# Another order of the SBUF ring slots for the dense layer's weight blocks

## The chip, the cores and the metric

The kernel runs on one core of a Trainium2 chip. The metric is the device time of one execution in microseconds (us). The kernel before was timed three times: median 1481.14 us, from 1480.87 to 1481.7. The profiled execution is the one of 1480.87 us.

The core has five engines that run on their own and meet through semaphores: TensorE (PE, matmuls; "PEld" is its weight load), VectorE (DVE), ScalarE (ACT), GpSimd (POOL) and SyncE (SP), which issues most of the DMAs.

## The reference

The reference is a two-layer decoder trunk over 256 rows of width 1024, all in float32:

```python
D_MODEL, SEQ, D_FF, N_EXPERTS, TOP_K = 1024, 256, 3584, 8, 2

# layer 0
h = h + gated_deltanet(rms_norm(h, a_norm[0]), ...)
hn = rms_norm(h, ffn_norm[0])
h = h + (silu(hn @ dense_w_gate) * (hn @ dense_w_up)) @ dense_w_down
# layer 1
k_sh, v_sh = shared_kv(h, ...)
h = h + sliding_window_attention(rms_norm(h, b_norm[0]), k_sh, v_sh, ...)
hn = rms_norm(h, ffn_norm[1])
for e in range(N_EXPERTS):
    y = y + gates[..., e:e + 1] * swiglu(hn, w_gate[e], w_up[e], w_down[e])
h = h + y
```

The change touches where weights lie in on-chip memory from the dense SwiGLU of layer 0 onward. What is computed stays the same.

## The kernel before

**Stages.** The DeltaNet layer runs up to about 190 us of the span, the dense SwiGLU from there to about 390 us, the attention to about 500 us, and the eight experts take the rest.

**Precision.** Each product of two float32 matrices is made from three fp32r matmuls: both factors are split into a high part (written by ACT as fp32r) and a low part (the raw word minus the high part, written by DVE). `dense_high` (L2058 in `L`-numbers of the profile) makes the high part of a weight block in one of four buffers. `dense_low` (L2710) writes the low part over the raw words in the ring slot. So the raw block lies in its slot until PE has used it.

**The ring.** The array `ring` has 7 slots of 2 MB each (128 partitions x 16 KB), each with a semaphore `slot_full` that counts its loads. The dense layer's weights are cut into `NB` = 54 blocks of 1 MB, numbered in the order in which PE uses them. Blocks 2n and 2n+1 share one slot and are called pair n here. `block_place` gives the slot: pair 26 lies in slot 0, every other pair n in `DSLOTS[n % 6]`, so six slots rotate. The static units after the dense layer (the K/V, query and output weights) and the experts' units take slots by `RING` through `slot_of`.

**The kinds of block.** "w" blocks are 512 rows x 512 columns of the gate or up matrix, "d" blocks are 256 rows of the down matrix, "t" blocks are sums of quarters of a weight matrix. Slices 3 to 6 of gate and up are computed with seven block products instead of eight, and these products need the sums: four per group ("quad"). Two of these (t,0 and t,2) are built by POOL's DMAs in a DRAM buffer `weight_sums` (`sums_start`, `sums_add`, the second with an accumulating DMA), and loaded like any other block. The other two (t,1 and t,3) are not loaded; DVE adds them from blocks in the ring: `second_sum` (L2849) and `fourth_sum` (L2856). For the first quad, whose blocks are 14 to 20, `second_sum` reads blocks 14 and 18 and writes the place of block 15. `fourth_sum` reads 15 and 17 and writes the place of 20.

The blocks around the change are, in order: 0-3 gate and up of slice 0; 4-7 gate of slices 1 and 2; 8, 9 down of slice 0; 10-13 up of slices 1 and 2; 14 to 20 the first quad (14 w, 15 t not loaded, 16 t, 17 w, 18 t, 19 w, 20 t not loaded); 21, 22 down of slice 1; 23 to 29 the second quad.

**What orders the work.** All order is written out by hand, each engine in its own program:

- SP issues the loads in block order (`dense_loads`). Blocks up to 11 wait for fixed points of the DeltaNet layer. Blocks from 12 on wait until `d_used`, which PE raises by one after each block's last matmul, has reached `block_before(m) + 1`: the block that held the same half slot before has been used.
- `block_landed` waits for `slot_full` at `block_uses`, which counts the loads of the whole pair: a consumer of either block of a pair waits for both.
- ACT and DVE go through m = 4, 5, ... in order. At step m, ACT makes the high part of block m once `d_used` is at `m - 3`, DVE its low part after that. Other steps are hung in between. In DVE's program `second_sum(0)` stands at step 13 before `dense_low(13)`, `fourth_sum(0)` at step 15, and behind it two products gate x up (`plain_hidden`, L2840), before `dense_low(15)`.
- After block 12, PE transposes a piece of the hidden rows (`hidden_turns`, L919), which needs the first of these products (`pr_ready`), and then waits for the low part of block 13.
- POOL issues the accumulating sums of the second pair of quads when `d_used` is at 10 (L798, L800, gate) and 12 (L798, L800, up), and behind them a 0.5 MB DMA of zeros (L847).

Of the kernel before, what the change touches and what calls it, by code (L numbers as in the profile page):

```python
# [55 lines left out]
FRONT = 2  # L56
A_TAPS = [4, 5, 6]
IN_R = [2, 3] + list(range(6, 16))
RING = [3, 6, 5, 1, 2, 4, 0]
FILLS = [("p", f) for f in range(4, 13)] + [("s", 0), ("p", 13), ("p", 14), ("p", 15)]  # L60
U_KV = U_FF
U_Q, U_O = U_KV + 1, U_KV + 3
# [8 lines left out]
QUADS = 2 * len(MIXED)  # L71
TSUMS = 2
SUMS = 8
DSLOTS = [1, 2, 4, 3, 6, 5]


def quad_pair(qd):
# [9 lines left out]
def dense_blocks():  # L87

    out = [("w", kind, 0, half) for kind in ("gate", "up") for half in range(2)]
    for p in range(1, PAIRS + 1):  # L90
        j = 2 * p - 1
        for kind in ("gate", "up"):
            if p in PLAIN:
                out += [("w", kind, j + sl, half) for sl in range(2) for half in range(2)]
            else:
                qd = 2 * MIXED.index(p) + (kind == "up")
                out += [("w", kind, j, 0), ("t", qd, 1), ("t", qd, 0), ("w", kind, j, 1), ("t", qd, 2),
                        ("w", kind, j + 1, 1), ("t", qd, 3)]
            if kind == "gate":
                out += [("d", max(0, 2 * p - 3), half) for half in range(2)]  # L100
            elif p > 1:
                out += [("d", 2 * p - 2, half) for half in range(2)]
    return out + [("d", j, half) for j in (NSL - 2, NSL - 1) for half in range(2)]


BLOCKS = dense_blocks()
NB = len(BLOCKS)


def pair_at(p, kind):  # L110
# [38 lines left out]
def block_loaded(m):  # L149

    return BLOCKS[m][0] != "t" or BLOCKS[m][2] % 2 == 0


def block_place(m):

    n = m // 2
    if n == NB // 2 - 1:
        return 0, m % 2
    return DSLOTS[n % 6], m % 2


def block_uses(m):

    s = block_place(m)[0]
    return uses_before(s) + sum(block_place(i)[0] == s and block_loaded(i) for i in range(m - m % 2 + 2))


def block_before(m):

    b = max((i for i in range(m) if block_place(i) == block_place(m)), default=-1)  # L170
    return b if b < 0 or block_loaded(b) else b - b % 2 + 1
# [12 lines left out]
def slot_of(n):  # L184

    if n == U_O + 1:
        return slot_of(U_KV)
    return (n % FRONT if n < U_OUT else 5 * (n - U_OUT)) if n < U_FF else RING[(n - U_FF) % SLOTS]

# [6 lines left out]
def uses(n):  # L196

    s = slot_of(n)
    blocks = sum(block_place(m)[0] == s and block_loaded(m) for m in range(NB)) if n >= U_KV else 0
    return sum(slot_of(m) == s for m in range(n + 1)) + blocks  # L200
# [93 lines left out]
def build(nc, x, a_norm, a_w_in, a_conv, a_log_decay, a_dt_bias, a_out_norm, a_w_out, kv_norm, kv_w,  # L294
# [6 lines left out]
    with ExitStack() as ctx:  # L301
# [3 lines left out]
        def sem(name):  # L305
# [6 lines left out]
        BS = TT * D  # L312
# [7 lines left out]
        ring_r = [nc.alloc_sbuf_tensor_at(f"ring_r{i}", [P, 2 * BS], F32R, offset=ring_at + 8 * BS * i)  # L320
                  for i in range(SLOTS)]
# [296 lines left out]
        def half_low(m, base):  # L618
# [3 lines left out]
        A_UNIT = {"kv": U_KV, "q": U_Q, "o": U_O}  # L622
        A_HIGH = {("kv", 0): [bufs_r[CBUF_R + 2], bufs_r[HS_R]],
                  ("q", 0): [ring_r[0][:, i * BS:(i + 1) * BS] for i in range(2)],
                  ("q", 1): [ring_r[RING[5]][:, i * BS:(i + 1) * BS] for i in range(2)],
                  ("o", 0): [ring_r[RING[4]][:, i * BS:(i + 1) * BS] for i in range(2)],
                  ("o", 1): [ring_r[RING[1]][:, i * BS:(i + 1) * BS] for i in range(2)]}

        def split_of(kind, n, half):

            return NB + SPLITS.index((kind, n, half)) + 1

# [47 lines left out]
        def load(eng, kind, src, s):  # L680
            dst = slot_r(s) if kind == "r" else slot_c(s)
            eng.dma_start(dst, src).then_inc(slot_full[s], 16)
# [5 lines left out]
        def _(sp):  # L688
            units = static_units()

            def dense_loads():
                for m in range(NB):
                    if not block_loaded(m):
                        continue
                    if m < 4:
                        sp.wait_ge(proj_mm, 16)
                    elif m < 6:
                        sp.wait_ge(vn_mm, 2)
                    elif m < 8:
                        sp.wait_ge(o_mm, 4)  # L700
                    elif m < 12:
                        sp.wait_ge(wo_mm, 4)
                    elif m < NB - 2:
                        sp.wait_ge(d_used, block_before(m) + 1)
                    else:
                        sp.wait_ge(d_used, quad_at(QUADS - 1) + 6)
                    if BLOCKS[m][0] == "t":
                        sp.wait_ge(sums_done, 16 * SUMS * (BLOCKS[m][1] // 2 + 1))
                    sp.dma_start(block_dst(m), block_src(m)).then_inc(slot_full[block_place(m)[0]], 16)
# [3 lines left out]
            for n, (kind, src) in enumerate(units):  # L713
# [14 lines left out]
                elif n >= U_KV:  # L728
                    sp.wait_ge(d_used, NB - 12 + 2 * (n - U_KV) + 2)
                load(sp, kind, src, slot_of(n))  # L730
# [2589 lines left out]
```

## Time and profile before

| | before |
|---|---|
| median of 3 runs | 1481.14 us |
| profiled execution | 1480.87 us |
| its span, first to last instruction | 1479.1 us |
| PE busy | 1467.2 us (99%) |
| DVE busy | 1249.3 us (84%) |
| ACT busy | 976.7 us (66%) |
| POOL busy | 142.9 us (10%) |
| DMA, mean over the span | 315 GB/s |
| dense layer, blocks 0 to 53 | about 192 to 400 us |

The span is the time between the first and the last instruction; 1.8 us of the execution lie around it. Busy shares are of the span. Since PE is busy nearly all the time, a time in which PE waits comes straight on top of the total, and an engine's idle time anywhere else is free until PE waits for it.

### The profile page before, as it was taken

Reading aid. Unit: us, or ns where it says so; the run is one execution under the profiler, and the core shown is the slowest. Engines: PE = TensorE matmul, PEld = TensorE weight load, DVE = VectorE, ACT = ScalarE, POOL = GpSimd, SP = SyncE. Lnnn points to the kernel's source line nnn. Section 1 sums busy time; section 2 is a strip of 40 time slices with the busy share of each in tenths; the row PEclk is TensorE's granted clock in tenths of the full one; section 3 lists DMA queues with packets and bytes.
Section 4 is the critical chain, followed back from the end, with each engine's and each line's share of the span. In section 5 each row is a group of like instructions: output and inputs, shape, how many; then the busy total and the mean of one; then the engine's idle time right before and its main releaser. Section 6 shows DMA issues by size and latency. Waiting matters only on the chain.

```text
span 1479.1 us, 20251 instructions
## 1 busy us (share of the span) xinstructions
PE 1467.2 (99%) x7852; PEld 1225.3 (83%) x7852; DVE 1249.3 (84%) x1097; ACT 976.7 (66%) x873; POOL 142.9 (10%) x97
## 2 busy tenths in 40 slices
PE   9999999999999999999999999999999999999998
PEld 7999978888887788888888888888888888888886
DVE  5977776799789698989889889898898898988985
ACT  4555544566565577776777776687776777777773
POOL 0481100101031000000000000000000000000000
PEclk9999999999999999999999999999999999999999
DMA  8359965976636299999999999999999999999990
GB/s 285 115 188 243 325 243 165 306 256 228 236 106 227 96 400 391 396 383 393 397 383 393 391 354 397 387 373 379 383 378 373 385 388 359 393 384 358 394 357 30
DMA packets 195560, 466.58 MB, mean 315 GB/s; under 512 B 6059, under 2 KB 6351, under 8 KB 195498
## 3 DMA queue, kind: packets, MB, share of 16 engines
q1 hardware_dynamic: 184656, 434.31, 78.8%
q0 software_dynamic: 10352, 30.98, 8.2%
q8 instruction: 43, 0.70, 0.2%
q10 hardware_dynamic: 490, 0.42, 0.1%
q14 instruction: 19, 0.16, 0.0%
HBM read 458.86 MB, written 24.67 MB: 327 GB/s over the span
## 4 chain that ended last, share of the span: by engine, by line
PE 95%; DVE 3%; DMA 1%; issue 0%; ACT 0%; POOL 0%; SPq 0%; DVEq 0%; ACTq 0%
PE bank L1783 14%; PE bank L1785 14%; PE bank L1784 14%; PE bank L1768 7%; PE bank L1770 7%; PE bank L1769 7%; PE bank L919 4%; PE bank L1006 2%; PE bank L1010 2%; PE bank L1336 2%; PE bank L1338 2%; PE bank L1337 2%; PE bank L1011 2%; PE bank L1012 2%; PE bank L1350 1%; PE bank L1352 1%
## 5 line engine op out<-in xcount | busy, mean ns | idle before, releaser
L3088 DVE TENSOR_TENSOR ring_r<-ring,buf_r 128x2048 fp32r<-128x2048 f32 x336 | 751.2, 2284 | 27.8 <-ACT buf_r L2277 27.8
L2277 ACT ACTIVATE buf_r<-ring 128x2048 fp32r<-128x2048 f32 x336 | 629.1, 1914 | 51.1 <-PE bank L1770 43.1
L1783 PE MATMUL bank<-ring_r,buf_r 128*128 128x512 f32 x896 | 354.5, 396 | 0.3 <-DVE buf_r L3208 0.3
L1785 PE MATMUL bank<-buf_r,buf_r 128*128 128x512 f32 x896 | 349.6, 390 | 0.0
L1784 PE MATMUL bank<-buf_r,buf_r 128*128 128x512 f32 x896 | 348.9, 389 | 0.0
L1785 PEld LDWEIGHTS bank<-buf_r,buf_r 128*128 128x128 f32 x896 | 168.0, 188 | 36.0
L1784 PEld LDWEIGHTS bank<-buf_r,buf_r 128*128 128x128 f32 x896 | 168.5, 188 | 33.5
L1783 PEld LDWEIGHTS bank<-ring_r,buf_r 128*128 128x128 f32 x896 | 168.3, 188 | 33.6 <-DVE buf_r L3208 0.4
L1768 PE MATMUL bank<-ring_r,buf_r 128*128 128x512 f32 x440 | 172.6, 392 | 0.1
L1770 PE MATMUL bank<-buf_r,buf_r 128*128 128x512 f32 x440 | 171.3, 389 | 0.0
L1769 PE MATMUL bank<-buf_r,buf_r 128*128 128x512 f32 x440 | 171.3, 389 | 0.0
L2302 ACT ACTIVATE buf_r<-bank 128x512 fp32r<-128x512 f32 x56 | 33.5, 599 | 178.1 <-PE bank L919 165.1
L2710 DVE TENSOR_TENSOR ring_r<-ring,buf_r 128x2048 fp32r<-128x2048 f32 x54 | 124.4, 2316 | 25.8 <-ACT buf_r L2058 25.6
L2058 ACT ACTIVATE buf_r<-ring 128x2048 fp32r<-128x2048 f32 x54 | 103.0, 1914 | 43.7 <-PE bank L1432 13.3
L1770 PEld LDWEIGHTS bank<-buf_r,buf_r 128*128 128x128 f32 x440 | 82.6, 188 | 17.3
L1768 PEld LDWEIGHTS bank<-ring_r,buf_r 128*128 128x128 f32 x440 | 82.6, 188 | 17.1 <-issue 0.5
L1769 PEld LDWEIGHTS bank<-buf_r,buf_r 128*128 128x128 f32 x440 | 82.6, 188 | 16.7
L3216 DVE TENSOR_TENSOR xbuf<-xbuf,bank 128x512 f32<-128x512 f32 x56 | 38.2, 682 | 38.3 <-PE bank L1785 38.2
L900 POOL DMA_INDIRECT hs<-normed_rows,rowid x7 | 21.6, 3084 | 469.7 <-DVE rowid L3195 469.7
L3221 DVE TENSOR_TENSOR buf_r<-bank,buf_r 128x512 fp32r<-128x512 f32 x56 | 38.4, 686 | 31.4 <-ACT buf_r L2302 31.4
L1010 PE MATMUL bank<-buf_r,ring_r 128*128 128x256 f32 x192 | 56.3, 293 | 0.1
L1011 PE MATMUL bank<-buf_r,ring_r 128*128 128x256 f32 x192 | 54.3, 283 | 0.0
(411 smaller groups left out, 2011.1 us busy)
## 6 DMA issues: line engine op xcount, KB each, us to landing
ring<-in_moe_w_gate SPq DMA_DIRECT2D x56, 2048.0 KB, 10.6
ring<-in_moe_w_up SPq DMA_DIRECT2D x56, 2048.0 KB, 11.0
ring<-in_moe_w_down SPq DMA_DIRECT2D x56, 2048.0 KB, 10.8
ring<-in_a_w_in SPq DMA_DIRECT2D x8, 2048.0 KB, 9.9
ring<-in_dense_w_down SPq DMA_DIRECT2D x14, 1024.0 KB, 6.3
ring<-in_dense_w_gate SPq DMA_DIRECT2D x12, 1024.0 KB, 7.5
ring<-in_dense_w_up SPq DMA_DIRECT2D x12, 1024.0 KB, 9.5
weight_sums<-in_dense_w_gate POOLq DMA_DIRECT2D x8, 1024.0 KB, 10.4
```

Source lines behind the costliest of these rows:

```text
L1010: pe.matmul(o, low, PXH[:, k, :], start=k == 0, stop=False)
L1011: pe.matmul(o, high, PXL[f >= N_Z][:, k, :], start=False, stop=False)
L1768: pe.matmul(o, hh, low[:, c], start=j == 0 and i == 0, stop=False)
L1769: pe.matmul(o, hl, high[:, c], start=False, stop=False)
L1770: ins = pe.matmul(o, hh, high[:, c], start=False, stop=j == NSL - 1 and i == 3)
L1783: pe.matmul(o, xh, low[:, c], start=k == 0, stop=False)
L1784: pe.matmul(o, xl, high[:, c], start=False, stop=False)
L1785: ins = pe.matmul(o, xh, high[:, c], start=False, stop=k == KT - 1)
L2058: act.activation(block_high(m), block_words(m), ACT.Copy).then_inc(d_wh, 1)
L2277: act.activation(HB[m % NHB], half_words(m, U_MOE), ACT.Copy).then_inc(m_wh, 1)
L2710: dve.tensor_tensor(block_low(m), block_words(m), block_high(m), ALU.subtract).then_inc(d_wl, 1)
L3088: dve.tensor_tensor(half_low(m, U_MOE), half_words(m, U_MOE), HB[m % NHB], ALU.subtract).then_inc(m_wl, 1)
```

## The change

The change exchanges the order of the slots. `RING` becomes `[1, 2, 4, 3, 6, 5, 0]`, and `DSLOTS`, which keeps its values, is now written as its first six entries. Pairs 0 to 5 stay where they were. From pair 6 on the rotation is turned by `SHORT` = (54 // 2 - 1 - 5) % 6 = 3: pair n lies in `DSLOTS[(n - 3) % 6]`. With these values pair 25, the last in rotation, ends at the last entry of the rotation. Three buffers of the attention's weights are named by slot number, since their place in `RING` has changed.

```diff
-RING = [3, 6, 5, 1, 2, 4, 0]
+RING = [1, 2, 4, 3, 6, 5, 0]
...
-DSLOTS = [1, 2, 4, 3, 6, 5]
+DSLOTS = RING[:6]
...
+SHORT = (NB // 2 - 1 - 5) % 6
...
 def block_place(m):
     n = m // 2
     if n == NB // 2 - 1:
         return 0, m % 2
-    return DSLOTS[n % 6], m % 2
+    return DSLOTS[n if n < 6 else (n - SHORT) % 6], m % 2
...
-                  ("q", 1): [ring_r[RING[5]][:, i * BS:(i + 1) * BS] for i in range(2)],
-                  ("o", 0): [ring_r[RING[4]][:, i * BS:(i + 1) * BS] for i in range(2)],
-                  ("o", 1): [ring_r[RING[1]][:, i * BS:(i + 1) * BS] for i in range(2)]}
+                  ("q", 1): [ring_r[5][:, i * BS:(i + 1) * BS] for i in range(2)],
+                  ("o", 0): [ring_r[6][:, i * BS:(i + 1) * BS] for i in range(2)],
+                  ("o", 1): [ring_r[2][:, i * BS:(i + 1) * BS] for i in range(2)]}
```

Slots and waits that follow from it, worked out from the functions above (the wait is SP's, on `d_used`, before the load of the block):

| pair | blocks | slot before | slot now | SP waits for, before | now |
|---|---|---|---|---|---|
| 6 | 12, 13 | 1 | 3 | 1, 2 | 7, 8 |
| 7 | 14 | 2 | 6 | 3 | 9 |
| 8 | 16, 17 | 4 | 5 | 5, 6 | 11, 12 |
| 9 | 18, 19 | 3 | 1 | 7, 8 | 1, 2 |
| 10 | 21 | 6 | 2 | 10 | 4 |
| 11 | 22, 23 | 5 | 4 | 11, 12 | 5, 6 |
| 12 | 25 | 1 | 3 | 14 | 14 |
| 13 | 26, 27 | 2 | 6 | 15, 16 | 15, 16 |

From pair 12 on, and for all later units, slot s before is slot p(s) now, with 3 to 1, 6 to 2, 5 to 4, 1 to 3, 2 to 6, 4 to 5, and each waits for the same count as before.

The instructions of every engine keep their order; only slots, the semaphores that belong to them, and the counts waited for change. In DVE's program, around steps 12 to 15 of the dense layer, the rows before are (`ring_r1_50` is slot 1 seen as fp32r, `buf_r` are the high parts, `slot_full3` is slot 3's semaphore):

```order
L2710 TENSOR_TENSOR ring_r1_50<-ring,buf_r2_58 128x2048 [waits d_wh]
L2787 TENSOR_TENSOR ring_r0_49<-ring,ring_r0_49 128x2048 [waits dx_high]
L2849 TENSOR_TENSOR ring<-ring 128x2048 [waits d_used,slot_full3,slot_full2]
L2710 TENSOR_TENSOR ring_r1_50<-ring,buf_r3_59 128x2048 [waits d_wh,v_seq]
L2710 TENSOR_TENSOR ring_r2_51<-ring,buf_r5_61 128x2048 [waits d_wh]
L2856 TENSOR_TENSOR ring<-ring 128x2048 [waits d_used,slot_full4]
L2840 TENSOR_TENSOR xbuf<-xbuf,bank7 128x512 [waits sg_ready,f_mm]
```

and now, one line number later in the file:

```order
L2711 TENSOR_TENSOR ring_r3_52<-ring,buf_r2_58 128x2048 [waits d_wh]
L2788 TENSOR_TENSOR ring_r0_49<-ring,ring_r0_49 128x2048 [waits dx_high]
L2850 TENSOR_TENSOR ring<-ring 128x2048 [waits d_used,slot_full1,slot_full6]
L2711 TENSOR_TENSOR ring_r3_52<-ring,buf_r3_59 128x2048 [waits d_wh,v_seq]
L2711 TENSOR_TENSOR ring_r6_55<-ring,buf_r5_61 128x2048 [waits d_wh]
L2857 TENSOR_TENSOR ring<-ring 128x2048 [waits d_used,slot_full5]
L2841 TENSOR_TENSOR xbuf<-xbuf,bank7 128x512 [waits sg_ready,f_mm]
```

The rows are the low part of block 12, the low part of the mixed rows, `second_sum(0)`, the low parts of 13 and 14, `fourth_sum(0)` and the first gate x up product. `second_sum(0)` waits for pair 9 (slot 3 before, slot 1 now) and pair 7 (slot 2, now 6).

In PE's program the same place, the end of block 12 and the beginning of block 13, reads before:

```order
L1432 MATMUL bank7<-buf_r2_58,buf_r4_60 128x512
L919 MATMUL bank5<-cst,xbuf 128x128 [waits pr_ready,ht_ready]
L919 MATMUL bank5<-cst,xbuf 128x128 x3
L1430 MATMUL bank6<-ring_r1_50,buf_r4_60 128x512 [waits d_wl]
L1431 MATMUL bank6<-buf_r3_59,buf_r1_57 128x512
```

and now:

```order
L1433 MATMUL bank7<-buf_r2_58,buf_r4_60 128x512
L920 MATMUL bank5<-cst,xbuf 128x128 [waits pr_ready,ht_ready]
L920 MATMUL bank5<-cst,xbuf 128x128 x3
L1431 MATMUL bank6<-ring_r3_52,buf_r4_60 128x512 [waits d_wl]
L1432 MATMUL bank6<-buf_r3_59,buf_r1_57 128x512
```

Nothing has moved there but the slot that is read.

## Rows read from the trace of the kernel before

**Rows 1.** The page: busy time of each engine, share of the span, instructions.

```profile
PE 1467.2 (99%) x7852; PEld 1225.3 (83%) x7852; DVE 1249.3 (84%) x1097; ACT 976.7 (66%) x873; POOL 142.9 (10%) x97
```

**Rows 2.** Windows, core 0: busy time and instructions per engine, granted clock, DMA share, GB/s.

```profile
200.00:250.00 50.00, 49.70 (x223) 40.79 (x222) 30.00 (x23) 25.88 (x27) 0.00 (x0) 1.00 0.54 194
262.00:286.00 24.00, 24.00 (x112) 19.55 (x112) 17.70 (x15) 14.37 (x13) 5.00 (x6) 1.00 1.09 273
```

**Rows 3.** Timeline of SP's DMA issues, 205 to 283 us.

```profile
start us, us, engine line op out<-in xcount [idle before <-releaser]
208.70 3.09 SPq L709 DMA_DIRECT2D ring<-in_dense_w_up  x2
228.71 0.37 SPq L709 DMA_DIRECT2D ring<-in_dense_w_gate  x1
239.59 0.37 SPq L709 DMA_DIRECT2D ring<-in_dense_w_gate  x1
250.47 5.81 SPq L709 DMA_DIRECT2D ring<-in_dense_w_down  x2
261.35 0.37 SPq L709 DMA_DIRECT2D ring<-in_dense_w_up  x1
```

**Rows 4.** Timeline of DVE, 246 to 264 us.

```profile
247.04 2.29 DVE L2710 TENSOR_TENSOR ring_r<-ring,buf_r 128x2048 fp32r<-128x2048 f32 x1 [2.72 <-ACT buf_r L2058]
251.45 2.29 DVE L2849 TENSOR_TENSOR ring<-ring 128x2048 f32<-128x2048 f32 x1
253.77 2.29 DVE L2710 TENSOR_TENSOR ring_r<-ring,buf_r 128x2048 fp32r<-128x2048 f32 x1
257.92 2.29 DVE L2710 TENSOR_TENSOR ring_r<-ring,buf_r 128x2048 fp32r<-128x2048 f32 x1 [1.86 <-ACT buf_r L2058]
260.13 2.28 DVE L2856 TENSOR_TENSOR ring<-ring 128x2048 f32<-128x2048 f32 x1
262.33 1.28 DVE L2840 TENSOR_TENSOR xbuf<-xbuf,bank 128x512 f32<-128x512 f32 x2
```

**Rows 5.** Timeline of PE at the end of block 12, and of block 13.

```profile
266.37 0.39 PE L1432 MATMUL bank<-buf_r,buf_r 128*128 128x512 f32 x1
266.60 0.60 PE L919 MATMUL bank<-cst,xbuf 128*128 128x128 f32 x4
266.95 0.48 PE L1430 MATMUL bank<-ring_r,buf_r 128*128 128x512 f32 x1
272.62 0.50 PE L1350 MATMUL bank<-ring_r,buf_r 128*128 128x512 f32 x1
```

**Rows 6.** Timeline of ACT: high parts of blocks 12 and 14.

```profile
245.09 1.92 ACT L2058 ACTIVATE buf_r<-ring 128x2048 fp32r<-128x2048 f32 x1 [1.30 <-PE bank L1338]
255.97 1.92 ACT L2058 ACTIVATE buf_r<-ring 128x2048 fp32r<-128x2048 f32 x1 [3.52 <-PE bank L1432]
```

**Rows 7.** DMA issues at 239.6, 228.7, 255.9, 261.4 and 262 us: KB, us to landing.

```profile
ring<-in_dense_w_gate SPq DMA_DIRECT2D x1, 1024.0 KB, 4.9
ring<-in_dense_w_gate SPq DMA_DIRECT2D x1, 1024.0 KB, 7.6
ring<-in_dense_w_down SPq DMA_DIRECT2D x1, 1024.0 KB, 10.3
ring<-in_dense_w_up SPq DMA_DIRECT2D x1, 1024.0 KB, 12.9
weight_sums<-in_dense_w_up POOLq DMA_DIRECT2D x2, 1024.0 KB, 20.1
```

**Rows 8.** DMA queues by window: 266 to 272; 250 to 259; 250 to 300; 286 to 290.

```profile
q0 software_dynamic: 390, 0.77, 68.7%
q1 hardware_dynamic: 394, 0.81, 40.0%
...
q0 software_dynamic: 422, 0.86, 52.2%
...
q0 software_dynamic: 2368, 4.77, 48.3%
...
q1 hardware_dynamic: 787, 1.57, 101.5%
```

**Rows 9.** DMA queues from 282 to 286 us.

```profile
q0 software_dynamic: 247, 0.69, 56.6%
q1 hardware_dynamic: 369, 0.72, 48.8%
```

## The prediction, made before the changed kernel ran

> **What bounds the kernel now.** I read the page's busy shares first: PE is busy for 1467.2 us [rows 1] of a span of 1479.1, which leaves it 11.9 us of idle time in all. So PE sets the end, and only what makes PE wait, or takes a wait away, moves the time. Next, the busy time by windows over the dense layer, where the first differing block lies: 49.70 of 50 us from 200 to 250, and all 24 us from 262 to 286 [rows 2]. The dense layer has no wait to win back. Then SP's timeline, to date the counts of `d_used`, since SP issues a load as soon as the count it waits for is there. The reader is to see in [rows 3] that block 12 goes out at 208.70 (count 1), 19 at 239.59 (count 8), 21 and 22 at 250.47 and 255.91 (counts 10 and 11; the row of two ends 5.81 us on, and an issue takes 0.37), and 23 at 261.35 (count 12). One block of the plain kind takes PE 5.4 us, as the steps between counts 10, 11 and 12 show. Last, DVE, PE and ACT at the place where these loads are consumed, and the DMA queues, for what a load costs there.
>
> **What the change does to the loads.** From pair 12 on every slot has a new name and every wait its old count; the same holds for attention and experts. I cost all of that at nothing: no instruction, byte or condition differs. If the place in SBUF had a price of its own, it would show in the experts' DVE and ACT durations. I see no row with a slot-dependent duration and leave it out on both sides.
>
> What differs is pairs 6 to 11. Pairs 6, 7 and 8 now wait for the block three pairs earlier, not six, so 12 and 13 are issued at counts 7 and 8, 14 at 9, 16 at 11, 17 at 12. Pairs 9 to 11 wait for counts that are long there, but they stand behind block 17 in SP's one queue. So:
>
> - Block 12 goes from 208.7 to about 234.1 (count 7; one block time before 239.59), 13 to 239.6, 14 to about 245.0, 16 to 255.9, 17 to 261.35.
> - Blocks 18, 19, 21, 22 and 23 follow at 261.7 to 263.4, half a microsecond apart. Blocks 18 and 19 are thus 27 and 22 us later than before; 23 is 2 us later.
>
> **Blocks 12, 13 and 14: covered.** ACT's high part of block 12 started at 245.09, released by PE [rows 6], and waits for both blocks of its pair. Block 13, issued at 239.59 like 19 before it, lands 4.9 us later [rows 7], at 244.5. If it needed 7.6 us, the next landing up in [rows 7], the low part of 12 would be 2.1 us later than 247.04 [rows 4], and PE starts block 12 at about 261.1. So this costs nothing; the cover is 12 us. Block 14, issued at 245.0, is wanted by ACT at 255.97 [rows 6]: nothing either.
>
> **Blocks 18 and 19: the wait.** `second_sum(0)` on DVE needs pair 9 in the ring, and it stands before the low part of block 13. It ran at 251.45 [rows 4]. Now its data are asked for at 262 only. Behind it on DVE stand, in order: low part of 13, low part of 14, `fourth_sum`, and the gate x up product of the first half slice. PE needs the last of these for its transposes right behind block 12, which it began at 266.60 [rows 5]. So PE stands from 266.6 until the product is there.
>
> From the landing of block 19 to that product DVE needs: `second_sum` 2.32 (253.77 - 251.45), the low parts 2.21 each (260.13 - 257.92), `fourth_sum` 2.20 (262.33 - 260.13), and one product of the two that take 1.28 together, 0.69: 9.63 us [rows 4]. Nothing hides it: ACT's high parts of 13 and 14 and the landing of 17 are earlier. I add 0.15 us for the hand-over to PE.
>
> **When does block 19 land?** At about 262 POOL issues its two accumulating sums, at the same count 12 as SP's block 17; they needed 20.1 us to land [rows 7]. In this crowd the single load of 261.35 took 12.9 us, against 4.9 alone. From 266 to 272, with both queues backed up, POOL's queue q0 moved 0.77 MB and SP's q1 0.81 MB, in 390 and 394 packets [rows 8]. That is 0.135 MB/us for q1, so 7.8 us for one block of 1.05 MB.
>
> Now four blocks in a row go through that. Block 16, issued at the time of the row with 10.3 us to landing, starts to flow at about 259.4 (266.2 less 1 us of completion, less 1.05 MB at the quicker rate of its 4 KB rows) and is through at 267.2; 17 at 275.0; 18 at 282.8.
>
> How long does q0 last? It moved 4.77 MB from 250 to 300 us, 0.86 of them by 259 [rows 8]. Of the other 3.91 the last 0.52 are the zeros. 3.39 MB at 0.77/6 = 0.128 MB/us last until 285.5, the zeros at 0.69/4 = 0.17 MB/us [rows 9] until 288.5. In that time q1 moves 0.36 MB of block 19 until 285.5 and 0.18 x 3 = 0.54 MB until 288.5. The last 0.15 MB go at the free rate, 1.57/4 = 0.39 MB/us [rows 8], in 0.4 us. With 1 us of completion block 19 lands at about 289.8; I take 289.6.
>
> PE resumes at 289.6 + 9.63 + 0.15 = 299.4. Against 266.6 this is 32.8 us.
>
> The DMA page of the Trainium skill (DMA: Bandwidth & Descriptors, Queues, rings and completion order) says that each DMA engine takes turns between the queues with work, a packet at a time. The equal packet counts above agree. By that rule the crowd holds the ring's loads to half the packets for as long as POOL's sums last, which is the sum just made.
>
> **The clock.** The granted clock is 1.00 in each window of [rows 2], the higher level of 2.4 GHz, and PE never rests there. The stall is the first long rest, and no row here shows what follows one. A clock above the full one does not exist in the rows, so it gains nothing. The cost lies between nothing and the whole of block 13, 266.95 to 272.62 [rows 5], taken twice: 5.7 us. I take 1.8, nearer to nothing, as nothing in the rows shows a lower level.
>
> TensorE: Matmul & The Clock Gate (the Trainium skill, Part 1) says that an idle array falls to 1.2 GHz and regains 2.4 GHz after work has resumed. That rule speaks for a positive cost. No run so far shows it here.
>
> **Behind block 13.** Nothing more is lost, I expect. DVE has the second product and the low part of 15 done 3.5 us after the first product, and PE needs that only after block 13 and 14. From step 17 on DVE waits for `d_used` 14, as before. Loads from block 25 on keep their distance to PE and meet no crowd, so their 12 to 14 us become 5. That frees nothing on PE, which did not wait there.
>
> **Sum.** 32.8 + 1.8 = 34.6 us on the profiled execution's 1480.87: 1515.5 us. The profiled execution is 0.3 us under the median of the runs shown, which I leave out of account.
>
> **The rivals.**
>
> 1. *The crowd doesn't hold the loads up.* If q1 got the free rate, block 17 would land at 261.35 + 4.9 = 266.3, and 18 and 19 after 2.7 us each (1.05 MB at 0.39), at 271.7. PE would resume at 271.7 + 9.78 = 281.5: 14.9 us, with 1.8 for the clock 16.7, 1497.6 us. For it: I know q1's share only with one or two loads queued, and POOL's DMAs might begin later when SP's burst goes first. Against it: 12.9 us for the single load of 261.35, and the equal packets. Chance 0.10.
> 2. *PE waits for the low part of 13 alone.* If the first product got done before the stall, PE would resume 4.53 us after the landing and not 9.63: 5.1 us less, 1510.4 us. Against it stands DVE's order, where the product is behind `fourth_sum`. Chance 0.04.
> 3. *The wait drags on.* The deep backlog could give q1 the slow 0.135 MB/us for all of block 19 (291.6, 2 us more), a second load could stand in the way (block 17's pair is also wanted at step 16), and the slower clock could last over blocks 13 to 16, some 14 us of PE work more: up to 1532 us. Chance 0.10.
> 4. *It is a renaming only, not slower.* The mechanism would be pair 9's load arriving before DVE's chain is due. The price is then zero, 1480.9 us, and POOL's accumulating sums, no longer slowed by the loads of 18 and 19, can give nothing since PE does not wait for them. It decides at a landing of block 19 by 266.6 - 9.8 = 256.8 us. SP cannot issue it before count 12, at 261.35. I give it 0.03, for a mistake in my reading of the counts.
>
> **How the numbers follow.** My forecast, 1508 to 1521 with 1515.5 in the middle, has 0.73. With rival 1 in part and rival 3 in part, the range is 1497 to 1523, and leaves out about 0.15. A change under 0.2% (3 us) could not be told from none. Only rival 4 is not slower: within 0.2% 0.02, faster 0.01, slower 0.97.
>
> **What would show it.** In PE's waits one wait of 30 to 35 us, in PE's L920 behind block 12, put down to DVE L2841; it would be 14 to 16 us by rival 1, on PE's L1431 and for DVE L2711 by rival 2. DVE idle before L2850 from about 251.5 to 289.6, released by a DMA. SP's issues of 18 to 23 in a bunch from 261.35. ACT's and DVE's counts and durations in the experts as before, and the distance from block 14 to the end as before. The forecast is wrong if PE's idle time in the dense layer grows by under 25 us, or if a second wait of several microseconds appears there or later.

## The result: slower by 36 us, and where they are in the profile

| | before | after |
|---|---|---|
| median | 1481.05 us (4 runs, 1480.87 to 1481.7) | 1517.05 us (4 runs, 1516.46 to 1517.25) |
| ratio, with its 95% interval | | 1.0242 (1.0224 to 1.026) |
| profiled execution | 1480.87 us | 1517.15 us |
| its span | 1479.1 us | 1515.3 us |

The forecast was 1515.5 us in a range of 1497 to 1523. The time lies 1.5 us above the 1515.5. Busy times are nearly those of [rows 1]; PE has 2.2 us more. The page of the changed kernel: the busy time of each engine, and two lines of the 40 slices, the busy tenths of PE and the granted clock.

```profile
PE 1469.4 (97%) x7852; PEld 1227.3 (81%) x7852; DVE 1249.1 (82%) x1097; ACT 976.5 (64%) x873; POOL 142.3 (9%) x97
PE   9999999199999999999999999999999999999998
PEclk9999999599999999999999999999999999999999
```

One slice, from 265 to 303 us, holds the hole. The same work is done in a longer span. PE's waits, with total, number and longest one, and DVE's:

```profile
PE bank L1431 <- DVE xbuf L2841: 33.5, 1, 33.5
PE bank L926 <- DVE zbuf L2415: 1.5, 1, 1.5
PE bank L1707 <- ACT buf_r L2359: 0.8, 1, 0.8
...
DVE ring L2850 <- DMA ring<-in_dense_w_gate: 36.3, 1, 36.3
```

So there is one wait of 33.5 us on PE, for the first gate x up product on DVE, and one of 36.3 us on DVE, in `second_sum`, for the load of block 19. DVE's timeline answers to [rows 4]: the same instructions, the gap in another place.

```profile
246.74 2.29 DVE L2711 TENSOR_TENSOR ring_r<-ring,buf_r 128x2048 fp32r<-128x2048 f32 x1 [2.72 <-ACT buf_r L2059]
287.52 2.29 DVE L2850 TENSOR_TENSOR ring<-ring 128x2048 f32<-128x2048 f32 x1 [36.29 <-DMA ring<-in_dense_w_gate]
289.85 4.49 DVE L2711 TENSOR_TENSOR ring_r<-ring,buf_r 128x2048 fp32r<-128x2048 f32 x2
294.26 2.29 DVE L2857 TENSOR_TENSOR ring<-ring 128x2048 f32<-128x2048 f32 x1
296.46 1.28 DVE L2841 TENSOR_TENSOR xbuf<-xbuf,bank 128x512 f32<-128x512 f32 x2
```

From the start of `second_sum` to the end of the first product are 9.6 us (296.46 + 0.64 - 287.52). SP's issues, against [rows 3]: 12 and 13 in the first row, then 14, 16, 17, 18 and 19.

```profile
233.84 5.81 SPq L710 DMA_DIRECT2D ring<-in_dense_w_up  x2
244.72 0.37 SPq L710 DMA_DIRECT2D ring<-in_dense_w_gate  x1
255.60 0.37 SPq L710 DMA_DIRECT2D ring<-weight_sums  x1
261.04 0.37 SPq L710 DMA_DIRECT2D ring<-in_dense_w_gate  x1
261.51 0.45 SPq L710 DMA_DIRECT2D ring<-weight_sums  x1
262.01 3.25 SPq L710 DMA_DIRECT2D ring<-in_dense_w_gate  x1
```

Their landings, in KB and us from issue: blocks 16, 17, 18 and 19, against [rows 7].

```profile
ring<-weight_sums SPq DMA_DIRECT2D x1, 1024.0 KB, 12.9
...
ring<-in_dense_w_gate SPq DMA_DIRECT2D x1, 1024.0 KB, 15.5
...
ring<-weight_sums SPq DMA_DIRECT2D x1, 1024.0 KB, 22.9
...
ring<-in_dense_w_gate SPq DMA_DIRECT2D x1, 1024.0 KB, 25.4
```

They land at 268.5, 276.5, 284.4 and 287.4: two steps of 8 us in the crowd, the last of 3 us with POOL's DMAs running out. The queues from 266 to 272 us, and POOL's queue from 250 to 259 (packets, MB, share), against [rows 8]:

```profile
q0 software_dynamic: 389, 0.79, 70.4%
q1 hardware_dynamic: 390, 0.77, 38.5%
...
q0 software_dynamic: 609, 1.21, 78.4%
```

The packets are again equal. But by 259 us q0 had moved 1.21 MB and not 0.86, since SP's queue had moved nothing beside it in that time (1.05 MB before, the load of 21 above all). Last, PE at the end of its wait and at the start of block 14, and the windows (granted clock is the third number from the end), against [rows 5] and [rows 2]. The first line is from the chain of work that ended last, and gives the first matmul after the wait:

```profile
297.20 0.80 PE bank L1431
298.64 0.63 PE L1431 MATMUL bank<-ring_r,buf_r 128*128 128x512 f32 x1
299.07 0.63 PE L1432 MATMUL bank<-buf_r,buf_r 128*128 128x512 f32 x1
302.48 0.67 PE L920 MATMUL bank<-cst,xbuf 128*128 128x128 f32 x4
302.90 0.48 PE L1431 MATMUL bank<-ring_r,buf_r 128*128 128x512 f32 x1
308.56 0.50 PE L1351 MATMUL bank<-ring_r,buf_r 128*128 128x512 f32 x1
...
266.00:296.00 30.00, 0.00 (x0) 0.00 (x0) 8.44 (x4) 1.91 (x1) 0.00 (x0) 0.54 0.99 301
302.00:304.00 2.00, 2.00 (x11) 1.57 (x10) 0.18 (x1) 0.81 (x2) 0.00 (x0) 0.85 0.00 0
304.00:308.00 4.00, 4.00 (x19) 3.30 (x18) 2.89 (x3) 1.58 (x1) 0.00 (x0) 1.00 0.00 0
```

In front of the transposes at 302.48 stand twelve matmuls of block 12, from 297.20 on. PE had thus stopped in the middle of block 12, before its second half (12 matmuls for the second row tile), and not behind it. The first of them starts 0.1 us behind the product's end at 297.10. After it they start 0.427 us apart, where the same twelve took 0.227 each before. There, this half began at

```profile
263.88 0.39 PE L1430 MATMUL bank<-ring_r,buf_r 128*128 128x512 f32 x1
```

The books, in this trace: the new trace runs 0.3 us early here (SP's 261.04 against 261.35), so PE was due at 263.57 and went on at 297.20: 33.6 us. From there to block 14 took 11.36 us (308.56 - 297.20), before 8.74 (272.62 - 263.88): 2.6 us more. Where the clock stays up (e8 and e9 below) the same stretch takes 8.87 and 8.89 us, so 2.5 of the 2.6 are the clock. Together 36.2 us, and the spans differ by 36.2. From block 14 to the end it is 1206.7 us, before 1206.5: elsewhere nothing is lost or won beyond 0.3 us.

### The profile page after: what moved, and what is told of

Same layout as the page of the kernel before. It is cut to its first block, busy times and chain, and to the rows that moved or that the text cites. A ratio compares the mean times of both kernels' runs of the same rounds, so it can differ in the third digit from the quotient of the medians.

```text
span 1515.3 us, 20257 instructions
## 1 busy us (share of the span) xinstructions
PE 1469.4 (97%) x7852; PEld 1227.3 (81%) x7852; DVE 1249.1 (82%) x1097; ACT 976.5 (64%) x873; POOL 142.3 (9%) x97
## 4 chain that ended last, share of the span: by engine, by line
PE 93%; DVE 3%; DMA 2%; ACT 1%; issue 1%; ACTq 0%; POOL 0%; SPq 0%; DVEq 0%; POOLq 0%
PE bank L1784 14%; PE bank L1786 13%; PE bank L1785 13%; PE bank L1769 7%; PE bank L1771 7%; PE bank L1770 7%; PE bank L920 4%; PE bank L1007 2%; DMA ring<-in_dense_w_gate 2%; PE bank L1011 2%; PE bank L1337 2%; PE bank L1339 2%; PE bank L1338 2%; PE bank L1012 2%; PE bank L1013 2%; PE bank L1351 1%
## 5 line engine op out<-in xcount | busy, mean ns | idle before, releaser
L3089 DVE TENSOR_TENSOR ring_r<-ring,buf_r 128x2048 fp32r<-128x2048 f32 x336 | 751.2, 2284 | 28.0 <-ACT buf_r L2278 28.0
L2278 ACT ACTIVATE buf_r<-ring 128x2048 fp32r<-128x2048 f32 x336 | 629.3, 1914 | 51.5 <-PE bank L1771 43.4
L1784 PE MATMUL bank<-ring_r,buf_r 128*128 128x512 f32 x896 | 354.7, 396 | 0.3 <-DVE buf_r L3209 0.3
L1785 PEld LDWEIGHTS bank<-buf_r,buf_r 128*128 128x128 f32 x896 | 168.6, 188 | 33.5
L1784 PEld LDWEIGHTS bank<-ring_r,buf_r 128*128 128x128 f32 x896 | 168.3, 188 | 33.5 <-DVE buf_r L3209 0.4
L1769 PE MATMUL bank<-ring_r,buf_r 128*128 128x512 f32 x440 | 172.9, 393 | 0.1
L2059 ACT ACTIVATE buf_r<-ring 128x2048 fp32r<-128x2048 f32 x54 | 103.1, 1914 | 76.7 <-DVE ring_r L2711 37.5
L2303 ACT ACTIVATE buf_r<-bank 128x512 fp32r<-128x512 f32 x56 | 33.5, 599 | 177.9 <-PE bank L920 164.8
L2711 DVE TENSOR_TENSOR ring_r<-ring,buf_r 128x2048 fp32r<-128x2048 f32 x54 | 124.4, 2313 | 25.8 <-ACT buf_r L2059 25.6
L1431 PE MATMUL bank<-ring_r,buf_r 128*128 128x512 f32 x64 | 26.2, 410 | 33.5 <-DVE xbuf L2841 33.5
L1011 PE MATMUL bank<-buf_r,ring_r 128*128 128x256 f32 x192 | 56.4, 294 | 0.1
## 6 DMA issues: line engine op xcount, KB each, us to landing
ring<-in_moe_w_gate SPq DMA_DIRECT2D x56, 2048.0 KB, 10.4
```

The lines of the kernel that those rows point to most:

```text
L1011: pe.matmul(o, low, PXH[:, k, :], start=k == 0, stop=False)
L1769: pe.matmul(o, hh, low[:, c], start=j == 0 and i == 0, stop=False)
L1784: pe.matmul(o, xh, low[:, c], start=k == 0, stop=False)
L1785: pe.matmul(o, xl, high[:, c], start=False, stop=False)
L2059: act.activation(block_high(m), block_words(m), ACT.Copy).then_inc(d_wh, 1)
L2278: act.activation(HB[m % NHB], half_words(m, U_MOE), ACT.Copy).then_inc(m_wh, 1)
```

## The experiments

All times are set against runs of the kernel before on the same chip: 1481.07 us for e1 to e4, 1480.95 for e5 to e8, 1480.83 for e9 and e10. The theory at the start: PE waits for what stands behind `second_sum` on DVE, and `second_sum` for block 19, which is late since it stands behind block 17 in SP's order and shares the DMA engines with POOL's sums.

| run | what | median us | above before | PE's long wait |
|---|---|---|---|---|
| change | | 1517.05 | 36.0 | 33.5 |
| e1_sp_first | loads of pairs 9 to 11 first | 1499.65 | 18.6 | 15.7 |
| e2_pool_late | POOL's sums at count 14 | 1506.13 | 25.1 | 17.8 |
| e3_before_pool_late | the same in before | 1486.07 | 5.0 | 2.6, in the second quad |
| e4_dve_order | DVE's order | 1504.82 | 23.8 | 20.4, before block 14 |
| e5_short5 | turned by 5 | 1482.22 | 1.3 | 1.4 |
| e6_short4 | turned by 4 | 1506.0 | 25.1 | 22.6 |
| e7_short2 | turned by 2 | 1520.34 | 39.4 | 37.6 |
| e8_warm | 36 filling matmuls | 1516.24 | 35.3 | 2.7 left |
| e9_warm38 | 38 filling matmuls | 1514.67 | 33.8 | 1.0 left |
| e10_sp_first_pool_late | e1 and e2 | 1494.54 | 13.7 | 5.4 |

### SP's order: a second wait comes to light

```diff
-                for m in range(NB):
+                order = list(range(12)) + list(range(18, 24)) + list(range(12, 18)) + list(range(24, NB))
+                for m in order:
```

> The change with its slots as they are, but SP issues the loads of blocks 18, 19, 21, 22 and 23 ahead of those of 12 to 17 (their places are free at counts 1 to 6). Theory (blocks 18 and 19 stand behind block 17 in SP's queue, and that alone costs the time): they go out from about 208 us, land before 230, second_sum runs at about 251, no long wait on TensorE, and the time is that of the kernel before, 1481 us (within 2). Rival (another slot in SBUF has a price of its own, or the shorter distance of pairs 6, 7 and 8): part of the 36 us stays, more than 3 us above 1481.

Measured: 1499.65 us, 18.6 over before, where the theory said 0. DVE's timeline:

```profile
251.25 2.28 DVE L2851 TENSOR_TENSOR ring<-ring 128x2048 f32<-128x2048 f32 x1
253.56 2.29 DVE L2712 TENSOR_TENSOR ring_r<-ring,buf_r 128x2048 fp32r<-128x2048 f32 x1
276.62 2.29 DVE L2858 TENSOR_TENSOR ring<-ring 128x2048 f32<-128x2048 f32 x1 [16.61 <-DMA ring<-in_dense_w_gate]
278.82 1.28 DVE L2842 TENSOR_TENSOR xbuf<-xbuf,bank 128x512 f32<-128x512 f32 x2
```

`second_sum` is back at 251.25, as the theory wanted. But the next sum, `fourth_sum`, now waits for block 17, issued at 261.14 as in the change. That block's load is late by its own count, 12 instead of 6, and its landing at 276.6 had been hidden behind the one of 19. The theory was right on block 19 and wrong in "that alone". The amended one: the first product is ready at the later of (landing of 19 + 9.6 us) and (landing of 17 + 2.9 us). The second gives 279.5 here, against 263.6: 15.9 us, and 15.7 were seen.

The rival that names of slots have a price is not needed for any of it. Slots are those of the change here, and the whole of the 18.6 us is this wait (15.7) and the slower stretch behind it (2.7 in this trace). The other half of the rival is what came true: the shorter distance of block 17, in pair 8, keeps these 18.6 us.

### POOL's sums out of the way

```diff
-                pool.wait_ge(d_used, pair_at(1, "up") + 2 * (qd - 2))
+                pool.wait_ge(d_used, pair_at(1, "up") + 4)
```

> The change, with POOL's two accumulating sums of the second pair of quads (and the zeros behind them) held back until d_used is at 14, which is after the stall. Theory (POOL's DMAs halve the rate of SP's loads): block 16 then lands 5 us after 255.6, 17 at 266, 18 and 19 2.7 us later each, 19 at 271.4 and not 287.4, so 16 us less than the change: 1501 us. Rival (a burst of loads is slow by itself, whatever POOL does): block 19 still lands after 280 us, time above 1510.

> The kernel before, with the same POOL DMAs held back to count 14. Both theories: no wait on TensorE appears or goes, 1481 us within 2; the load of block 23 takes 5 us and not 12.9. If it is slower, the sums come too late for the second pair of quads, and the run before it has to be read with that.

The edit moves the sums of both quads, four DMAs, those of count 10 too. Measured: 1506.13 and 1486.07 us. The first is 5 us above its theory and 4 below its rival. Holding the sums back costs the kernel before 5.0 us, which I had put at nothing, so the two are read against each other: the turn costs 20.1 us without the crowd, 36.0 with it. The crowd is 16 us of the loss, as forecast. The trace says the same without that difference: PE's long wait is 17.8 us and not 33.5. In e2, block 19 had landed at 272.2, so a burst of loads is not slow by itself:

```profile
272.25 2.29 DVE L2850 TENSOR_TENSOR ring<-ring 128x2048 f32<-128x2048 f32 x1 [20.64 <-DMA ring<-in_dense_w_gate]
```

Part of the 5.0 us of e3 is the clock. PE's wait there is 2.6 us, in the second quad, where the loads now meet the sums. The windows around it:

```profile
298.00:300.00 2.00, 0.52 (x3) 0.10 (x1) 1.97 (x2) 0.00 (x0) 0.00 (x0) 1.00 1.08 264
300.00:302.00 2.00, 0.92 (x4) 0.79 (x5) 2.00 (x3) 0.34 (x1) 0.00 (x0) 1.00 1.10 264
302.00:304.00 2.00, 2.00 (x7) 1.53 (x6) 2.00 (x2) 2.00 (x2) 0.00 (x0) 0.52 1.11 270
304.00:306.00 2.00, 2.00 (x8) 1.56 (x7) 2.00 (x2) 2.00 (x3) 0.00 (x0) 0.63 1.07 301
```

After a rest of 2.6 us PE has the lower level, 1.2 GHz, for most of 4 us, although it is at work again. So a wait of 2.6 us and a second one of 0.4 cost 5.0 in all. The same kind of rest does not always do this. In e2, PE waits 3.0 us at that place, up to 322.46, and the clock stays at 1.00:

```profile
320.00:322.00 2.00, 0.00 (x0) 0.00 (x0) 1.97 (x2) 0.00 (x0) 0.00 (x0) 1.00 1.11 270
322.00:324.00 2.00, 1.54 (x7) 1.28 (x8) 2.00 (x4) 0.96 (x2) 0.00 (x0) 1.00 1.10 261
324.00:326.00 2.00, 2.00 (x11) 1.65 (x10) 2.00 (x2) 2.00 (x3) 0.00 (x0) 1.00 1.09 296
```

The rests of 2.5 us in e10 and of 2.7 us in the profiled execution of e8 left it at 1.00 as well. What decides between these cases stays open.

### DVE's order

```diff
-                    act.wait_ge(d_wl, m - 4 if BLOCKS[m][2] == 3 else m - 1)
+                    act.wait_ge(d_wl, m - 4 if BLOCKS[m][2] == 3 else m if m == quad_at(0) + 1 else m - 1)
...
-                    if m == s - 1:
+                    if m == s - 1 and qd > 0:
                         second_sum(qd)
-                    if m == s + 1:
+                    if m == s + 1 and qd > 0:
                         fourth_sum(qd)
...
-                        if m == pair_at(p, "up") + 5 + i // 2 * 2:
+                        if m == pair_at(p, "up") + 4 + i // 2:
                             plain_hidden(p, i // 2, i % 2)
+                if m == quad_at(0):
+                    second_sum(0)
+                if m == quad_at(0) + 1:
+                    fourth_sum(0)
```

> The change, with DVE's program turned round at the stall: the first two gate x up products and second_sum behind the low part of block 13 (step 14), the other two products and fourth_sum behind the low part of 14 (step 15). ScalarE's high part of block 15 waits for one low part more. Theory (TensorE waits only for what stands behind second_sum on DVE): block 19 still lands at about 287.4, TensorE works through blocks 12 and 13 and stands from 272.3 until second_sum, low 14 and one product are done, 287.4 + 2.3 + 2.2 + 0.7 = 292.6; with 2.4 for the clock and 0.5 behind it 23 us above before, 1504 us. Rival (TensorE waits for the loads themselves): the wait stays at 33 us, 1517 us.

Measured: 1504.82 us. PE went on through blocks 12 and 13 and waited only before block 14, at L1351, for the third product:

```profile
PE bank L1351 <- DVE xbuf L2841: 20.4, 1, 20.4
```

`second_sum` began at 287.68 in this run, as late as in the change, so no load had become faster. With the load as late as in the change, the order of DVE's work alone is worth 12 us: PE waits for what DVE has to do behind the load. The low part of block 14 writes over the words that `second_sum` reads, so `second_sum` can't go further back than this.

### The turn in other sizes

The edit sets `SHORT` to 5, 4 and 2 and turns `RING` with it:

```diff
-RING = [1, 2, 4, 3, 6, 5, 0]
+SHORT = 5
+RING = [[1, 2, 4, 3, 6, 5][(21 - SHORT + i) % 6] for i in range(6)] + [0]
...
-DSLOTS = RING[:6]
+DSLOTS = [1, 2, 4, 3, 6, 5]
...
-SHORT = (NB // 2 - 1 - 5) % 6
...
-                  ("q", 1): [ring_r[5][:, i * BS:(i + 1) * BS] for i in range(2)],
+                  ("q", 1): [ring_r[RING[5]][:, i * BS:(i + 1) * BS] for i in range(2)],
```

and the other two buffers by `RING[4]` and `RING[1]` in the same way. A turn by 0 is the kernel before. A turn by 5, 4, 3 or 2 leaves pairs 6 to 11 waiting for the pair five, four, three or two earlier, where it was six.

> SHORT is 5 and not 3, RING turned to match: pairs 6 to 11 wait for the pair five earlier. Blocks 16 and 17 go out at counts 7 and 8, 18 at 9 (about 244.7), 19 at 10 (about 250.2), which lands 5 us later, at 255.2. Theory (the landing of block 19 plus 9.6 us of DVE against TensorE's need of the first product at 263.9): second_sum 3.7 us later than before, product ready at 264.8, a wait of about 1 us: 1482 us. Rival (any shift of the rotation costs by itself, in proportion to its size): a third of the loss or more, 1493 us.

> SHORT is 4: pairs 6 to 11 wait for the pair four earlier. Block 18 goes out at count 11 (255.6), 19 at count 12 (261.0), with only block 18 ahead of it. Theory: 18 takes 12.9 us as block 16 did in the change, 19 takes 15.5 as block 17 did, so it lands at 276.5 and not 287.4; 10.9 us less than the change, 1506 us. Rival (the loss is set by SP's count alone, not by how much stands ahead in the queue): as the change, 1517 us.

> SHORT is 2: block 12 goes out at count 9, 13 at 10 (250), 14 at 11 (255.6), and 16 to 19 right behind it. Theory: one block more stands ahead of 19 in the crowd than in the change, but 19 is issued 5 us earlier; four blocks at 0.135 MB/us and the last at the free rate give about 290: 2.7 us more than the change, 1519.7 us. The high part of block 12 waits for the landing of 13 at 255 and is still in time. Rival (what counts is the count SP waits for before block 19, here 11 and not 12): 5 us less than the change, 1512 us.

Measured: 1482.22, 1506.0 and 1520.34 us, within 0.7 us of the theory each time, and away from each rival. A distance shorter by one pair, two, three and four costs 1.3, 25.1, 36.0 and 39.4 us. That is no line. The 1.3 us of e5 are at the edge of what the times can tell (the ratio's interval is 1.0000 to 1.0019), but its trace has the wait. The first step keeps block 19 ahead of POOL's second sums, and its landing at 255.3 uses up the slack that DVE's chain had. The second puts 18 and 19 into the crowd; the later ones only add what stands ahead of 19.

In e7 the number came right by two misses. SP did not get to issue block 19 until 265.65, because its issue of 18 took 8.37 us with the loads ahead still under way, where an issue alone takes 0.37. The load landed at 291.7 and not at 290, which made PE's wait longer, and the clock took 1 us less than in the change: from the end of the wait to block 14 are 10.3 us in e7 (10.4 in e6), and 11.4 in the change. The two nearly cancel. PE's waits in the three runs:

```profile
PE bank L1431 <- DVE xbuf L2841: 1.4, 1, 1.4
...
PE bank L1431 <- DVE xbuf L2841: 22.6, 1, 22.6
...
PE bank L1431 <- DVE xbuf L2841: 37.6, 1, 37.6
```

In e5 the windows show the clock at 1.00 on both sides of its short rest, and the loss is the rest alone.

### What the clock costs

The edit puts matmuls on constants into a free PSUM bank ahead of the wait; they are no part of the result.

```diff
+                            if m == 12 and t == 1:
+                                warm(TURN_BANK, 36)
                             if half == 0 and free[2 * sl + t]:
```

> The change, with 36 float32 matmuls on constants (128x512, into a PSUM bank that is free there) ahead of TensorE's long wait in block 12, about 31 us of work at 0.87 us each. Theory (the slower clock after the rest costs 2.4 us): the granted clock stays at 1.00 up to the wait's end, 1514.6 us. Rival (the 12 slow matmuls are an artefact of the record, or the rest costs something else): 1517 us. If the filling takes more than the 33.5 us of the wait, the time is longer by the difference.

> As the run with 36 filling matmuls, with 38 (0.855 us each in that run's trace, so 32.5 us of a wait of 33.6). There one profiled execution kept the clock at 1.00 and took 1514.3 us, the timed ones 1516.1 to 1516.5, with 2.7 us of rest left. Theory (the rest that was left let the clock fall in the timed runs): with 1 us of rest all runs stay at 1.00, 1514.3 us median. Rival (the profiled execution was a stray, the clock costs nothing): 1516.3 us again.

Measured: 36 of them gave 1516.24 us (1514.27 to 1516.49), 38 gave 1514.67 (1514.44 to 1515.83). The profiled execution of e8 is the one of 1514.27. In it the clock stays at 1.00 and the twelve matmuls of block 12 start 0.23 us apart:

```profile
290.00:298.00 8.00, 5.30 (x15) 2.42 (x14) 8.00 (x6) 1.91 (x1) 0.00 (x0) 1.00 0.50 188
298.00:300.00 2.00, 2.00 (x10) 1.60 (x9) 1.90 (x1) 0.00 (x0) 0.00 (x0) 1.00 0.00 0
```

With 38, 1.0 us of rest is left and the median is 33.8 us above before, where the change is 36.0 above. The clock is thus worth 2.2 us by the medians and 2.5 by the traces. That the clock fell in the slower executions of e8, after a rest of 2.7 us, is only argued: none of them was profiled, and their mean granted clocks (0.997 and 0.998, against 0.998 for the fast one) do not tell. Against the forecast for e9, one execution of four was slow there too, 1515.83 us, at a mean clock of 0.997 against 0.999 for the other three. That fits a fallen clock but does not show it, as a run of the kernel before had 0.997 too.

### Both hidden waits at once

> Loads of pairs 9 to 11 ahead in SP's order, and POOL's second sums held back to count 14. Without the first the wait of fourth_sum for block 17 was hidden behind that of second_sum for block 19; the run with only the first showed block 17 landing at 276.6 and 18.6 us over before. Theory (the end is the later of landing 19 plus 9.6 and landing 17 plus 2.9 us): block 17, issued at 261.1, lands at 266.1, TensorE resumes at 269.0 and not 263.6: 5.5 us, 2.4 for the clock, and the 5.0 that holding back the sums cost the kernel before: 1494 us. Rival (a third wait stands behind these): above 1497.

The edits are those of e1 and e2. Measured: 1494.54 us. PE's waits:

```profile
PE bank L1432 <- DVE xbuf L2842: 5.4, 1, 5.4
PE bank L1338 <- DVE ring_r L2712: 4.2, 2, 2.5
```

The first is the landing of block 17 at about 267.8 (5.1 us after its issue, in a trace that runs 1.5 us late here), with 2.9 us behind it; the others are those that held-back sums bring in e3 too, somewhat longer. No third wait stands behind the two at this place. No version here beats the kernel before, and none could by this route: it has no wait there to remove.

## Why the prediction was right, and which steps missed

- **One wait, at this place, through this chain.** Right: PE has one new wait above 0.7 us, for L2841, through `second_sum` and the load of 19. e4, which changes only the order on DVE, and e5 to e7, which change only the distance, bear it out.
- **The rest is free.** Right. Blocks 12, 13 and 14 were in time (the low part of 12 at 246.74, as in [rows 4] but for 0.3), attention and experts took as long as before (1206.7 us from block 14 to the end, 1206.5 before), and loads 25 to 28 took 5.3 to 5.5 us instead of 12 to 14, with no gain. The durations of the low and high parts in the experts, 2284 and 1914 ns, are the same in both traces although six of the seven slots there have another number, which speaks against a price of the place in SBUF. One reading was off without effect: the low part of 15 was done 2.8 us after the first product, not 3.5, which counts from the product's start.
- **DVE's chain.** 9.63 us forecast, 9.58 measured.
- **Block 19's landing.** 289.6 forecast, 287.4 measured, of which 0.3 is the trace's offset. The rate of 0.135 MB/us was right (0.77 MB in 6 us). The missed term is q0's work left at 259: I took 3.91 MB from a trace in which two more loads ran beside it. With 1.21 MB moved by then it was 0.35 less, 2.7 us at q0's rate, which by the forecast's own rates puts the landing 1.7 us earlier.
- **SP's issues.** Missed: "half a microsecond apart" for 18 to 23, "in a bunch from 261.35". Only 18 and 19 went out so, at 261.51 and 262.01. The issue of 19 took 3.25 us, 21 followed at 265.30, 22 at 273.06, 23 at 276.99, while three or more earlier loads were still under way. It cost nothing here, since `second_sum` needs only 18 and 19; in e7 it delayed block 19 itself.
- **Where PE stops.** Missed: "PE needs the last of these for its transposes right behind block 12". The second half of block 12 already waits for the first product, since it writes the PSUM bank that this product reads. In the clock of the trace before, PE stopped at 263.9 and not 266.6, which makes the wait 2.7 us longer. The sign was wrong with it: the forecast named L920 behind block 12, and the wait is at L1431, inside it. The wait is in the code of `plain_blocks` (`pr_ready, pr + 1`), and I read only the one behind the block. It also means that DVE's chain had 0.85 us to spare before (product ready at 263.02, wanted at 263.88, with 1.86 us of idle time inside the chain), so that even the smallest turn, e5, had a wait.
- **The clock.** 1.8 forecast, 2.6 measured in the trace for the slower stretch behind the wait, 2.5 of it the clock. The 1.8 was a guess between two ends. TensorE: Matmul & The Clock Gate (the Trainium skill, Part 1) says that an idle array falls to 1.2 GHz and regains 2.4 GHz after work has resumed. This trace agrees: the mean is 0.54 from 266 to 296 us, and twelve slow matmuls follow before it is at 1.00 again.
- **The sum.** Landing, stop and clock missed by -1.9, +2.7 and +0.8 us, together +1.6: 34.6 us forecast, 36.2 in the trace. That the total is so near is in part luck, since the first two nearly cancel.
- **Block 17.** The forecast says "the landing of 17 [is] earlier" and leaves it there. True, but it was a wait of its own of 15.9 us, hidden behind the larger. It did not touch the number. It would have ruined any forecast of the obvious repair, as e1's expectation shows.
- **Rival 1** (no crowd) was priced at 16.7 us. Its measured counterpart is 20.1 (e2 against e3); the difference is mainly the 2.7 us of where PE stops, and 0.7 of the clock. The equal packets and block 19's landing at 287.4 rule it out for the change itself. Of the others none came: the wait is for L2841 and not for L2711 (rival 2), nothing more waits behind it (rival 3), and the price is not zero (rival 4).

## What to carry to other kernels

A ring's slot order is a prefetch distance: write down, for each load, the count that it waits for and everything behind it in the same issue queue, and then look for the consumer that needs it first, which may be one that reads two slots ahead of its turn. The price of a late load is that of the queue in the moment it is issued (5 us alone, 25 us in this crowd), plus all that its waiting engine has queued behind it. Before undoing one late load, compute the next one behind it: waits hidden behind a larger one show only when that is gone.

## What the runs showed of the hardware

- A 1 MB load on SP's queue took 4.9 us alone, 12.9 to 15.5 with POOL's accumulating DMAs beside it, and the two queues moved equal numbers of packets (389 and 390 in 6 us). DMA: Bandwidth & Descriptors (the Trainium skill, Queues, rings and completion order) says that each engine takes turns between queues by packets, and the trace agrees.
- Both together moved 1.56 MB in 6 us, 0.26 MB/us, where loads alone move 0.39: the accumulating DMAs cost more than their share of bytes (70.4% of the DMA engines' time for 0.79 MB, against 38.5% for the loads' 0.77).
- An issue on SP's queue took 0.37 us with little under way and 3.25 to 8.37 us with three or more earlier loads still under way (the change and e7). What waits behind it in SP's program goes out later than its own count says.
- A rest of 2.6 us on TensorE was followed by a stretch at the granted clock of 0.52 to 0.63, and 5.0 us were lost in all. Rests of 2.5, 2.7 and 3.0 us in other runs left the clock at 1.00. So did one of 1.4 us, which cost 1.3.
- After long rests (15.7 to 37.6 us) the stretch behind the wait took 1.5 to 2.7 us longer than at the full clock: 1.5 after the longest, 2.7 after the shortest of them, so it did not grow with the rest.
